# Attention 2: the division of the powers by their sum, moved from VectorE to GpSimd

## The diff under test

`divide` leaves VectorE and goes to GpSimd, where it stands in tick u ahead of the low part of the query block. Of its six instructions on VectorE (one sum, one reciprocal, four products of 128x256) three are made on GpSimd: the sum, a power with the exponent -1 (read from a small tile that is filled once with -1.0), and one product of 128x4x256 whose second operand is the reciprocal of each head, repeated along the row. The three wait for one another. The event `p2_nrm` is raised by the product.

```diff
+        minus_one = small[:, 84:88]
...
-            def divide(u):
-                st, pr, k0 = STU[u % 3], PRU[u % 3], blocks_of(u)[1]
-                den, es = st[:, 4:8], st[:, 8:12]
-                w.wait_ge("p2_esx", u)
-                e.tensor_tensor(den, den, es, A_).then_inc(*w.up("p2_den", u))
-                w.own()
-                e.reciprocal(den, den).then_inc(*w.up("p2_rden", u))
-                w.own()
-                for i in range(4):
-                    e.tensor_scalar(pr[:, i, k0:256], pr[:, i, k0:256], den[:, i:i + 1], None, M).then_inc(
-                        *w.up("p2_n", u, i, also=[("p2_nrm", u)] if i == 3 else []))
...
-                if 1 <= u < 33:
-                    divide(u - 1)
...
+            e.memset(minus_one, -1.0).then_inc(*w.up("x_lo_p", "minus_one"))
+
+            def divide(u):
+                st, pr, k0 = STU[u % 3], PRU[u % 3], blocks_of(u)[1]
+                den, es = st[:, 4:8], st[:, 8:12]
+                w.wait_ge("p2_exp", u, 3)
+                w.wait_ge("p2_esx", u)
+                w.own()
+                e.tensor_tensor(den, den, es, A_).then_inc(*w.up("x_lo_p", "p2_den", u))
+                w.own()
+                e.tensor_tensor(den, den, minus_one, ALU.pow).then_inc(*w.up("x_lo_p", "p2_rden", u))
+                w.own()
+                e.tensor_tensor(pr[:, :, k0:256], pr[:, :, k0:256],
+                                den.rearrange("p (a u) -> p a u", u=1).broadcast_to([128, 4, 256 - k0]), M).then_inc(
+                                    *w.up("x_lo_p", "p2_n", u, also=[("p2_nrm", u)]))
+
             def tick(u):
+                if 1 <= u < 33:
+                    divide(u - 1)
                 if 8 <= u < 36 and u % 4 == 0:
```

More of the change, by code:

```diff
@@ L44 @@
     "rope_dve": "turn_zero rope_t rope_x rope",
-    "p2_dve": "s2_in p2_max p2_mx p2_es p2_den p2_rden p2_n zo2 o3",
+    "p2_dve": "s2_in p2_max p2_mx p2_es zo2 o3",
     "o3_dve": "o3_b h2",
```

## What the kernel has to compute

```python
    m = jnp.maximum(jnp.max(scores, axis=-1, keepdims=True), sink)
    p = jnp.exp(scores - m)
    denom = jnp.sum(p, axis=-1, keepdims=True) + jnp.exp(sink - m)
    p = (p / denom).astype(v.dtype)
    out = jnp.einsum("bnkgqs,bnskd->bnqkgd", p, vb)
```

## Where the time went without the edit

| | |
|---|---|
| median of three runs | 3053.16 us |
| the profiled execution, its own time | 3053.03 us |
| its span, first to last instruction | 3051.2 us |
| mean granted TensorE clock | 0.991 |
| TensorE matmuls busy | 2957.6 us, 97% of the span |
| VectorE busy | 1650.4 us, 54% |
| ScalarE busy | 1165.2 us, 38% |
| GpSimd busy | 994.7 us, 33% |

### Its profile

How to read it: one execution, slowest core, us unless ns; L and a number is a source line. 1 busy time by engine, 2 the same in 40 slices (tenths; PEclk the granted TensorE clock), 3 DMA queues, 4 the chain that set the end, 5 groups by cost and what they waited for, 6 DMA issues and landing times.

```text
span 3051.2 us, 37933 instructions
## 1 busy us (share of the span) xinstructions
PE 2957.6 (97%) x15222; PEld 2393.2 (78%) x15222; DVE 1650.4 (54%) x2710; ACT 1165.2 (38%) x1987; POOL 994.7 (33%) x716
## 2 busy tenths in 40 slices
PE   8999999999999999999999999999999999999998
PEld 7876668887878888887888866777877888888887
DVE  6989760025546654233233577777656645534436
ACT  3125662222441121223333267546546533332344
POOL 3210002223417785234531212321111234442542
PEclk9999999999999999999999999999999999999999
DMA  4110001113413333113342201332222155443323
GB/s 135 49 40 22 15 15 52 50 51 120 134 60 88 88 96 97 43 51 124 104 133 66 60 29 56 125 113 69 61 66 70 50 150 126 150 141 110 107 80 111
DMA packets 257408, 252.19 MB, mean 83 GB/s; under 512 B 16304, under 2 KB 198704, under 8 KB 256208
## 3 DMA queue, kind: packets, MB, share of 16 engines
q1 hardware_dynamic: 232624, 198.15, 21.7%
q10 hardware_dynamic: 24608, 51.62, 5.2%
HBM read 209.22 MB, written 38.80 MB: 81 GB/s over the span
## 4 chain that ended last, share of the span: by engine, by line
PE 80%; DVE 10%; ACT 5%; DMA 2%; issue 2%; POOL 1%; SPq 1%; ACTq 0%; DVEq 0%
PE psum L579 24%; PE psum L581 23%; PE psum L580 23%; PE psum L585 3%; DMA arena<-in_w_in 2%; DVE arena L2989 2%; DVE arena L2446 1%; PE psum L792 1%; ACT WS L1260 1%; PE psum L969 1%; PE psum L762 1%; PE psum L993 1%; DVE XL L2311 1%; DVE arena L2401 1%; SPq L3731 1%
## 5 line engine op out<-in xcount | busy, mean ns | idle before, releaser
L3293 POOL TENSOR_TENSOR WS<-arena,WS 128x1024 fp32r<-128x1024 f32 (+1 forms) x295 | 722.8, 2456 | 1649.7 <-ACT WS L1260 1649.6
L579 PE MATMUL psum<-XH,WS 128*128 128x512 f32 x2600 | 1031.1, 397 | 16.7 <-ACT arena L2070 3.5
L581 PE MATMUL psum<-XH,WS 128*128 128x512 f32 x2600 | 1015.8, 391 | 0.0
L580 PE MATMUL psum<-XL,WS 128*128 128x512 f32 x2600 | 1014.6, 390 | 0.0
L579 PEld LDWEIGHTS psum<-XH,WS 128*128 128x128 f32 x2600 | 489.8, 188 | 134.4 <-issue 13.2
L1260 ACT ACTIVATE WS<-arena 128x1024 fp32r<-128x1024 f32 (+1 forms) x295 | 308.2, 1052 | 745.0 <-PE psum L581 258.4
L581 PEld LDWEIGHTS psum<-XH,WS 128*128 128x128 f32 x2600 | 489.2, 188 | 103.8
L580 PEld LDWEIGHTS psum<-XL,WS 128*128 128x128 f32 x2600 | 490.2, 189 | 96.8
L579 PE MATMUL psum<-WS,XH 128*128 128x512 f32 x960 | 377.7, 393 | 12.1 <-POOL WS L3293 8.7
L580 PE MATMUL psum<-WS,XH 128*128 128x512 f32 x960 | 374.6, 390 | 0.0
L581 PE MATMUL psum<-WS,XL 128*128 128x512 f32 x960 | 374.6, 390 | 0.0
(11 more groups left out here) (305 smaller groups left out, 2907.1 us busy)
## 6 DMA issues: line engine op xcount, KB each, us to landing
arena<-in_w_in SPq DMA_DIRECT2D x85, 512.0 KB, 3.8
arena<-in_w_out SPq DMA_DIRECT2D x48, 512.0 KB, 3.7
arena<-in_w_in_even SPq DMA_DIRECT2D x48, 512.0 KB, 4.0
arena<-in_w_out_even SPq DMA_DIRECT2D x32, 512.0 KB, 3.7
h_spill<-arena ACTq DMA_DIRECT2D x24, 512.0 KB, 3.1
arena<-s_table SPq DMA_DIRECT2D x8, 1536.0 KB, 6.8
arena<-in_w_in_odd SPq DMA_DIRECT2D x18, 512.0 KB, 3.8
s_table<-arena SPq DMA_DIRECT2D x32, 256.0 KB, 3.0
```

Source lines behind the costliest of these rows:

```text
L579: e.matmul(ps, wh, xh, start=start, stop=False)
L580: e.matmul(ps, wh, xl, start=False, stop=False)
L581: return e.matmul(ps, wl, xh, start=False, stop=stop)
L3293: e.tensor_tensor(lo, x, hi.bitcast(F32), SUB).then_inc(*w.up("w_lo", u))
```

## A guess before measuring

TensorE, 97% busy, was taken as the bound. Losses of 3 (first units), 17 (weight blocks and groups), 6 (from unit 23) and 10 us (clock) make 36, on 3053.03 us giving 3089 us; range 3062 to 3135 us.

## Timing with the edit

New time over old: 1.0096, so slower.

The changed kernel took 3081.72 us (median of four runs, 3078.59 to 3084.64), beside 3052.47 us for the kernel before on the same chip (3051.66 to 3054.39). The ratio is 1.0096, with a 95% interval of 1.0084 to 1.0108: slower by 29 us. The profiled execution took 3084.41 us, so it is one of the longer ones.

What follows compares the result with a forecast made beforehand.

Steps and rivals of the forecast that it cites:

- the hold: GpSimd's division on SBUF holds VectorE's small L2876 of later units, in units 15 and 16: 2.5 us a group.
- the clock: TensorE at half clock for 3 us behind each of seven waits, at weight blocks and in the last part: 10 us.
- the last part of the stage: From unit 23 on, five units' divisions (23 to 26 and 28) stand late behind splits, passing lateness on: about 6 us.
- What bounds the kernel, and what VectorE's division was worth: TensorE bounds at 97% busy; taking the division off VectorE is worth at most 9.8 us of TensorE's waits.
- The division's length, 3.4 us: Per unit on GpSimd: sum 0.39 us, power 0.65, product 2.36; it fits the 5.07 us between powers and transposes.
- The queue, 2.4 us at each weight block: On GpSimd the division stands behind query and weight block splits, so transposes of units like 12 start 2.4 us later.
- the walk from unit 12 to 16: Unit-by-unit timing of divisions, powers and held L2876: a group of four units takes 4.9 us more.
- the signs: Changed profile: L2877's mean well above before, held in most units; forecast wrong if it stayed at its 164 ns median.
- 3, 2.4, 2.5 and two times 1.5: Up to unit 8's split: 3 us in units 0 to 3, 2.4 queue at unit 4, then hold and clock.
- A cheap division: Rival: GpSimd's division takes 2.1 us, a group about 1.7 us more, 3063 us in all; chance 0.14.
- The wait that goes with nothing in its place: Rival: TensorE loses its 9.8 us of waits, 3043 us, if the whole division takes under 1.1 us; chance 0.05.
- The slow power: Rival: power of 2.4 us or more, 5.2 us per unit, no longer fitting ordinary units, 3131 us; chance 0.17.

Runs made afterwards that it cites:

- the kernels without the small sums: VectorE's three small maximum-and-sink instructions per unit left out of the changed kernel and of the kernel before: 3070.69 us and 3043.84 us.
- the 12 products: The changed kernel with 12 identity-matrix products on TensorE ahead of the transposes' wait in units 4, 8 and 12: 3071.77 us, ratio 1.0058.

## Review

### Why the prediction was right, and where it was not

The forecast was a loss of 36 us by a division of 3.4 us on GpSimd that stands behind the splits; it was 29 us. The time lies in the range. The main part of the mechanism, TensorE's wait for a division queued behind the splits, is the forecast's; the hold, the clock and the last part of the stage were mis-sized, and that some of the errors offset each other is luck.

- **What bounds the kernel, and what VectorE's division was worth.** At most the 9.8 us of the earlier trace rows was said. Without any division the kernel is 11 us faster, within the interval. Right.
- **The division's length, 3.4 us.** From the start of the sum to the end of the product it is 3.26 (1854.23 to 1857.49). The sum is nearly right and its terms are not: the addition 0.20 for 0.39, the power 1.01 for 0.65, the product 1.89 for 2.36. The product with a repeated operand is cheaper than a split of the same size, though far from the 1.32 of the lower end. By the rule of the Trainium skill's "GPSIMD Engine Reference" (section 3.1) it was an estimated 2.2 us; the measured 1.89 is below that, and the measurement decides.
- **The queue, 2.4 us at each weight block.** The transposes of units 8, 12 and 16 waited 4.19, 4.19 and 2.85 us instead of 1.70, 1.69 and 0.36, 2.5 more each. Right. At unit 4 the queue cost more than was said: 4.10 us, where the kernel before had no wait. Same tick instead of the next removed 20 us of the 29.
- **The hold, 2.5 us a group.** Of the right kind and too large: 1.1 us (1.65 less 0.52 us, TensorE's wait for the gate at the same place before, 1853.17), through one L2877 per group held for 1.29 us. I had two of them held, in units 15 and 16. Nor was the hold seen where I said it would be: I wrote that I would be wrong if L2877 stayed at its median of 164 ns, and it did, with a mean of 578 (543 before), so most units were not held, as the walk from unit 12 to 16 and the signs had it. The other small one, L2879, went from a mean of 170 to 429, which I had not thought of. The page "SBUF — State Buffer" of the Trainium skill (section "Who interferes with whom") says that a VectorE instruction with two inputs in SBUF contends with a GpSimd instruction that reads SBUF, and the trace agrees where the two meet (L2877 ended with GpSimd's product). The price on the path is small: the waits for the gate grew by 4.2 us in sum, and the kernels without the small sums still lost 26.9 of the 29.
- **The clock, seven times 1.5 us.** Three times 2 to 3.5 us. The sum of 10 was near the 8 to 10 that the 12 products gave back, from nearly twice the price and less than half the places; that is luck. I had the price from a wait of 2.3 us, behind which the half clock lasted 3 us; behind 4.19 us at unit 8 it lasted from 1830 to 1836. Behind the 2.85 us at unit 16 (1885.01), and in the last part, where I had put two of the seven and the waits were at most 1.84 us, the clock stayed at 1.00. The length of the wait alone does not tell: it fell behind 2.10 us in the kernel with 12 products.
- **By piece**, with the clock where I had put it: up to the split of unit 8 I had 3, 2.4, 2.5 and two times 1.5, 10.9 us, measured 9.5 with other parts: TensorE waited 1.2 us more at the first transposes, 0.8 more for the gate and 4.1 at unit 4, and 3.4 are left for the clock. The next two groups 6.4 each, measured 6.3 and 6.3, by compensation: 1.4 us too much for the hold, and for the clock 2.6 to 2.7 us are left where I had 1.5 (the 12 products gave back 2.3 and 2.1 there). From 16 to 20 the last 2.4 and 1.5, 3.9, measured 2.5: the wait grew by the 2.5, and the clock did not fall. Units 20 to 24 nothing, measured 0.3. From 24 on 6 and 3, 9 us, measured 3.4. The step that failed in size is this last part: the clock did not fall there, and TensorE's waits for the division grew by 4.0 us, from 3.7 to 7.7, and not by 6: five late divisions did not all pass their lateness on. What in the last part absorbs it no run here isolates.
- **The rivals.** A cheap division (2.1 us, 3063 us) was near the truth for the kernel without power, which has a division of 2.2 us and took 3064.5. The wait that goes with nothing in its place (3043) is the kernel without any division, 3041. Both times are close, and in the changed kernel neither condition was met. The steps of the first one's walk were not followed in a trace, so its closeness says little of them. The slow power (2.4 us or more) is out with 1.01.

### What to carry to other kernels

When work moves to an engine that is mostly idle, look at what stands ahead of it in that engine's queue at the moment when its result is due, and not at the engine's load: waiting for 3.3 us of work a unit, on an engine 33% busy, cost 36 us here, and two thirds of the net loss of 29 went by putting it ahead of two other instructions. A late result on TensorE is paid for more than once, as a wait, as what is late behind it, and as half clock after it. And an engine that waits in order for something new delays all that stands behind that wait, so list those instructions before adding it.

### What the runs showed of the hardware

- A power of 128x4 on GpSimd took 1.01 us, five times the addition of the same size (0.20).
- A 128x1024 product on GpSimd in which one operand repeats along the row took 1.89 us, and a 128x1024 subtraction of two full operands beside it 2.35.
- GpSimd's work can hold a VectorE operation with one tile and a constant too: L2879 (128x4) took 0.17 us undisturbed, and 2.21 beside a split.
- 28 float32 products of 128x128 by the identity took 6.52 us, 0.23 each. Each counts as two matmuls in the trace.
- Useless matmuls in three waits of 4.1 to 4.2 us left the granted clock at 1.00 behind them, where it was 0.50 behind the empty waits, and made the kernel 10 us faster.
- The clock fell to 0.50 behind one wait of 2.10 us (12 products, 1844.25) and stayed at 1.00 behind one of 2.85 (the changed kernel, 1885.01).
